# A transformer block on eight cores: stages reordered, stick-breaking weights as products of sigmoids, first loads cut by input part

**Profile.** The page is one execution under the profiler, slowest core; times in us unless marked ns, Lnnn a source line. Parts: engine busy times, 40 slices in busy tenths (PEclk is TensorE's granted clock), DMA queues, the critical chain, the costliest instruction groups (busy, mean ns, idle before and its releaser), DMA issues.

```text
span 541.6 us, 6017 instructions; the slowest of 8 cores (531.5 to 541.6 us)
## 1 busy us (share of the span) xinstructions
PE 503.1 (93%) x2352; PEld 417.3 (77%) x2352; DVE 363.1 (67%) x366; ACT 286.7 (53%) x321; POOL 0.2 (0%) x4
## 2 busy tenths in 40 slices
PE   0999899999999999995959899999999999999995
PEld 0887688888888888863757789978888778888884
DVE  2873982317875453668495978699755788788683
ACT  3825454345654204652443544576654796666653
POOL 0000000000000000000000000000000000000000
PEclk9989999999889999996979959988989998888899
DMA  8840001839792000032000584879995779999901
GB/s 239 305 127 1 1 0 27 285 116 322 261 299 90 0 1 1 12 144 77 2 0 1 189 250 150 266 235 301 326 300 166 223 225 324 333 349 350 342 22 39
DMA packets 13564, 90.72 MB, mean 168 GB/s; under 512 B 1632, under 2 KB 1888, under 8 KB 3040
## 3 DMA queue, kind: packets, MB, share of 16 engines
q1 hardware_dynamic: 12816, 88.63, 49.8%
q10 hardware_dynamic: 720, 1.70, 1.0%
HBM read 89.81 MB, written 0.52 MB: 167 GB/s over the span
## 4 chain that ended last, share of the span: by engine, by line
PE 80%; DVE 9%; issue 6%; ACT 3%; DMA 2%; ACTq 0%; SPq 0%; DVEq 0%
PE ps L325 44%; PE ps L312 16%; PE ps L765 6%; PE ps L544 3%; DVE W_lo L815 3%; DMA x_raw<-x_t 2%; PE ps L523 1%; DVE el L1058 1%; PE ps L522 1%; PE ps L439 1%; PE ps L533 1%; PE ps L468 1%; PE ps L338 1%; PE ps L693 1%; DVE Kb L818 1%
## 5 line engine op out<-in xcount | busy, mean ns | idle before, releaser
L815 DVE TENSOR_TENSOR W_lo<-raw,W_hi 128x2048 fp32r<-128x2048 f32 x78 | 176.7, 2286 | 51.8 <-ACT W_hi L1276 51.4
L1276 ACT ACTIVATE W_hi<-raw 128x2048 fp32r<-128x2048 f32 (+1 forms) x77 | 144.8, 1891 | 74.5 <-PE ps L325 45.1
L325 PE MATMUL ps<-W_hi,X_hi 128*128 128x512 f32 x184 | 75.1, 408 | 2.4 <-DVE fx L860 2.4
L325 PE MATMUL ps<-W_hi,X_lo 128*128 128x512 f32 x184 | 73.5, 399 | 0.0
L325 PE MATMUL ps<-W_lo,X_hi 128*128 128x512 f32 x184 | 73.2, 398 | 0.0
L312 PE MATMUL ps<-X_hi,W_hi 128*128 128x512 f32 x128 | 44.0, 427 | 19.6 <-DVE X_lo L840 12.9
L312 PEld LDWEIGHTS ps<-X_hi,W_hi 128*128 128x128 f32 x128 | 25.1, 203 | 26.2 <-issue 21.6
L325 PEld LDWEIGHTS ps<-W_hi,X_hi 128*128 128x128 f32 x184 | 35.7, 194 | 9.5 <-DVE fx L860 2.8
L312 PE MATMUL ps<-X_lo,W_hi 128*128 128x512 f32 x128 | 42.1, 412 | 0.0
L312 PE MATMUL ps<-X_hi,W_lo 128*128 128x512 f32 x128 | 41.8, 409 | 0.0
L325 PEld LDWEIGHTS ps<-W_hi,X_lo 128*128 128x128 f32 x184 | 35.7, 194 | 7.7
(11 more groups left out here) (228 smaller groups left out, 841.3 us busy)
## 6 DMA issues: line engine op xcount, KB each, us to landing
raw<-weights SPq DMA_DIRECT2D x79, 1024.0 KB, 8.1
x_raw<-x_t SPq DMA_DIRECT2D x3, 1024.0 KB, 12.1
raw<-weights SPq DMA_DIRECT2D x2, 512.0 KB, 8.3
x_raw<-x_t SPq DMA_DIRECT2D x2, 512.0 KB, 9.0
mask<-constants ACTq DMA_DIRECT2D x1, 512.0 KB, 3.6
X<-x_own ACTq DMA_DIRECT2D x1, 512.0 KB, 4.8
gfin<-g_final_rows ACTq DMA_DIRECT2D x1, 512.0 KB, 5.9
out_own<-X SPq DMA_DIRECT2D x2, 256.0 KB, 2.4
```

Source lines behind the costliest of these rows:

```text
L325: mm = pe.matmul(bank, a(kx + k), w, start=(first and k == 0 and n == 0), stop=(last and k == 3 and n == 2), skip_group_check=True)
L815: dve.tensor_tensor(W_lo[s][:], raw[RAW_SLOT[u]][:], W_hi[s][:].bitcast(F32), ALU.subtract).then_inc(sem["lo_dve"], 1)
L1276: return act.activation(dst, src, func, **kw)
```

**Timings so far.**

| | before |
|---|---|
| median of 3 runs | 536.13 us (535.18 to 536.85) |
| profiled execution, slowest core (7) | span 541.6 us |
| spans of the 8 cores in it | 531.5 to 541.6 us |
| TensorE busy | 503.1 us (93%) |
| VectorE busy | 363.1 us (67%) |
| ScalarE busy | 286.7 us (53%) |
| DMA | 90.72 MB, mean 168 GB/s |
| TensorE's mean granted clock, core 7 | 0.914 |

**Task.**

```python
h = rms_norm(x, g_mix)                                   # 1024 tokens x 1024
q_a, f_a, i_a, o_a, q_b, k_b, v_b = split(h @ w_in)      # each 512 wide
# HGRN-2 mixer: 4 heads of 128, a gated linear recurrence
f = lb + (1 - lb) * sigmoid(f_a); k = 1 - f
S_t = f_t * S_(t-1) + k_t (x) i_t;  o_t = silu(q_t) . S_t
y_a = rms_norm(o) * silu(o_a)
# stick-breaking attention: 8 heads of 64, causal (key_pos < q_pos)
z = q_b k_b^T / 8
log_rest = where(causal, log_sigmoid(-z), 0)
between = reversed_cumsum(log_rest) - log_rest
y_b = where(causal, exp(log_sigmoid(z) + between), 0) @ v_b
gate_a, gate_b = split(sigmoid(h @ w_gate))
x = x + (gate_a * (y_a @ w_proj_a) + gate_b * (y_b @ w_proj_b)) @ w_out
x = x + cross_attention(rms_norm(x), rms_norm(mem))      # 4 heads of 256, 256 memory tokens
x = x + swiglu(rms_norm(x), w_ffn_in, w_ffn_out)         # D_FF 2816
return rms_norm(x, g_final)
```

**Modification.**

- The stream begins with the forget gate's weights, loaded in six pieces, each ahead of the input part that it goes with. Three heads are computed for one input part (k) at a time, with the products of the low halves last; the fourth head follows, in banks of its own.
- The order of the stages: forget gate, attention's values, own queries, attention's keys with the attention of the eight heads, HGRN values with its levels and the gates, and then the keys of the memory in one block. The own queries of HGRN and its output gate lie among the attention's keys.
- The keys are scaled by R (the reciprocal norm of each token) once, as they leave PSUM, and no longer once in every head's scores. The causal mask is added by TensorE, as a product of the identity with negm.
- The weight of a key is sigmoid(z) times the product of sigmoid(-z) over the keys between, by a scan that multiplies, in place of Exp, Ln, prefix sum and Exp. One ScalarE instruction takes the whole turned matrix, of which VectorE took half.
- The diagonal of HGRN's scores is taken in the last of the 7 levels, and the eighth one goes.
- From unit 25 on, 7 raw buffers are used in turn, where there were 6. Most units ahead of it use two raw buffers, and six gate units use W place 1 one after the other.

The diff, cut to its core:

```diff
-U_MEM = 20
-U_K, U_KM, U_WA, U_WB, U_OUT, U_XQ, U_XO, U_FFN = 21, 23, 27, 29, 31, 36, 43, 47
+U_F, U_V, U_QB, U_K0, U_QA, U_K1, U_G, U_I, U_GATE, U_MEM = 0, 2, 4, 6, 7, 9, 10, 12, 14, 22
+U_KM, U_WA, U_WB, U_OUT, U_XQ, U_XO, U_FFN = 23, 27, 29, 31, 36, 43, 47
 U_VM = (35, 40, 41, 42)
 
 FFN = ([("in", 0, 0), ("in", 1, 0), ("in", 0, 1), ("in", 1, 1), ("in", 2, 0), ("out", 0), ("in", 2, 1), ("out", 1)]
...
-RAW_SLOT = ([0, 1, 0, 1] + [8, 0, 1, 9, 0, 1, 8, 6, 7, 0, 1, 6, 7, 0] + [1, 6, 0, 1, 0, 1, 0]
-            + [(2, 3, 4, 5, 0, 1)[(u - 25) % 6] for u in range(25, UNITS)])
-W_SLOT = ([0, 1, 0, 1] + [(2, 0, 1)[(u - 4) % 3] for u in range(U_QB, U_V)] + [1, 0, None, 1, 0, 1, 4, 0, 1, 4, 0, 1, 4]
+RAW_SLOT = ([0, 1, 6, 0, 1, 0, 1, 0, 1, 0, 1, 0, 1, 0] + [1, 0] * 4 + [6, 1, 0]
+            + [(2, 3, 4, 5, 0, 1, 6)[(u - 25) % 7] for u in range(25, UNITS)])
+W_SLOT = ([0, 1, 2, 0, 1, 1, 2, 1, 1, 0, 1, 1, 2, 0] + [1] * 6 + [2, 1, None, 0, 2, 1, 0, 2, 1, 4, 0]
           + [(2, 3, 0, 1, 4)[(u - 31) % 5] for u in range(31, UNITS)])
 
-HI_BY = ["dve" if u in (1, 2, 3) else "act" for u in range(UNITS)]
...
+F_PIECES = [(0, 384), (384, 768), (768, 1536), (1536, 2048), (2048, 3200), (3200, 4096)]
+F_PIECE_OF = (0, 1, 2, 2, 3, 4, 4, 4)
+def f_column(h, k):
+    if h < 3:
+        return (k * 384 if k < 5 else 2048 + (k - 5) * 384) + h * P
+    return 1920 if k == 0 else 3200 + (k - 1) * P
...
-            begin(U_F)
-            first_forget(1, 0, 2)
-            for k in range(2, KT):
-                for h in range(2):
-                    mm = first_forget(h, k, k + 1)
-                    if k == KT - 1:
-                        tick(mm, f"f{h}")
-            begin(U_F + 1)
-            forget(2, 0, 4)
-            pe.wait_ge(sem["x_sq"], KT - 1)
-            pe.wait_ge(sem["ones_made"], 1)
-            for c in range(2):
-                mm = pe.matmul(ps[:, 6 + c, :], ones[:], SQ[:, c * HALF:(c + 1) * HALF], start=True, stop=True)
-            mm.then_inc(sem["norm0_pe"], 1)
-            tick(forget(2, 4, KT), "f2")
+            def forget(h, k, n):
+                w, x = ((F_hi, X_hi), (F_lo, X_hi), (F_hi, X_lo))[n]
+                c = f_column(h, k)
+                for bank, cols in halves(2 * h):
+                    mm = pe.matmul(bank, w[:, c:c + P], x[:, k, cols], start=(k == 0 and n == 0), stop=(k == KT - 1 and n == 2),
+                                   skip_group_check=True)
+                return mm
...
+            for k in range(KT - 1):
+                pe.wait_ge(sem["f_hi"], F_PIECE_OF[k] + 1)
+                pe.wait_ge(sem["x_hi"], k + 1)
+                for n in range(3):
+                    if n == 1:
+                        pe.wait_ge(sem["f_lo"], F_PIECE_OF[k] + 1)
+                    elif n == 2:
+                        pe.wait_ge(sem["x_lo"], k + 1)
+                    for h in range(3):
+                        forget(h, k, n)
+                if k == 5:
+                    pe.wait_ge(sem["x_sq"], KT - 1)
+                    pe.wait_ge(sem["ones_made"], 1)
+                    for c in range(2):
+                        mm = pe.matmul(ps[:, 6 + c, :], ones[:], SQ[:, c * HALF:(c + 1) * HALF], start=True, stop=True)
+                    mm.then_inc(sem["norm0_pe"], 1)
+            pe.wait_ge(sem["x_hi"], KT)
...
+            pe.wait_ge(sem["f_hi"], len(F_PIECES))
+            pe.wait_ge(sem["f_lo"], len(F_PIECES))
             pe.wait_ge(sem["r_ready"], 1)
-            for t in range(8):
-                mm = pe.matmul(ps[:, 6, t:t + 1], SQ[:, t * P:(t + 1) * P], ones[:, 0:1], start=True, stop=True)
-            mm.then_inc(sem["norm0_pe"], 1)
-            pe.wait_ge(sem["f_left"], 1)
-            tick(forget(3, 0, KT), "f3")
+            for k in range(KT):
+                for n in range(3):
+                    mm = forget(3, k, n)
+                if k == 3:
+                    pe.wait_ge(sem["f_left"], 1)
+                    for t in range(8):
+                        own_sum = pe.matmul(ps[:, 1, t:t + 1], SQ[:, t * P:(t + 1) * P], ones[:, 0:1], start=True, stop=True)
+                    own_sum.then_inc(sem["norm0_pe"], 1)
+            tick(mm, "f3")
...
             pe.wait_ge(sem["f_left"], 3)
-            token_tiles("i", U_I, {0: lambda: turn_keys(0), 1: lambda: turn_keys(1), 5: lambda: turn_keys(2), 7: lambda: turn_keys(3)})
-            def own_unit(u):
-                b = (u - U_QB) // 2
-                begin(u)
-                if u % 2 == 0:
-                    if b < 2:
-                        pe.wait_ge(sem["i_left"], 6 - b)
-                    elif b < 5:
-                        pe.wait_ge(sem["q_left"], b - 1)
+            for t in range(4):
+                token_tile("v", t, 0)
+            turn_keys(0)
+            token_tile("v", 0, 1)
+            turn_keys(1)
+            token_tile("v", 1, 1)
+            pe.wait_ge(sem["f_left"], 4)
+            own_unit(U_QB, 0, 6)
+            token_tile("v", 2, 1)
+            token_tile("v", 3, 1)
+            own_unit(U_QB + 1, 1, 6)
+            for t in range(4, 8):
+                token_tile("v", t, 0)
+                if t == 5:
+                    pe.wait_ge(sem["q_left"], 1)
+                    turn(7, qbtok, 4, "qbT_pe")
+            turn_keys(2)
+            token_tile("v", 4, 1)
+            token_tile("v", 5, 1)
+            turn_keys(3)
+            token_tile("v", 6, 1)
+            token_tile("v", 7, 1)
...
+            def scores(h):
+                pe.wait_ge(sem["kb_ready"], 2 * (h // 2 + 1))
+                if h == 0:
+                    pe.wait_ge(sem["kdT_done"], HEADS)
+                    pe.wait_ge(sem["qb_ready"], 2)
+                    pe.wait_ge(sem["rounded"], 2)
+                else:
+                    pe.wait_ge(sem["sn_made"], h)
+                for c in range(2):
+                    cols = slice(c * HALF, (c + 1) * HALF)
+                    pe.matmul(ps[:, c, :], qb_hi[:, h, :], Kb[h % 2][:, cols], start=True, stop=False, skip_group_check=True)
+                    mm = pe.matmul(ps[:, c, :], qb_lo[:, h, :], Kb[h % 2][:, cols], start=False, stop=(c == 1), skip_group_check=True)
+                    if c == 0:
+                        pe.matmul(ps[:, 0, 0:P], ident_r[:], negm_r[:], start=False, stop=True, skip_group_check=True)
+                mm.then_inc(sem["z_pe"], 1)
+            def turn_a(h):
+                pe.wait_ge(sem["a_done"], h + 1)
+                if h:
+                    pe.wait_ge(sem["aT_evac"], h)
+                else:
+                    pe.wait_ge(sem["qb_ready"], 2)
+                for c in range(8):
+                    mm = pe.transpose(ps[:, 6 + c // 4, (c % 4) * P:(c % 4 + 1) * P], sp[h % 2][:, c * P:(c + 1) * P], ident[:])
+                mm.then_inc(sem["aT_pe"], 1)
...
+            keys(0, 0, 4)
+            pe.wait_ge(sem["v_left"], 7)
+            own_unit(U_QA, 0, 4)
+            keys(1, 0, 1)
+            scores(0)
+            keys(1, 1, 2)
+            scores(1)
+            keys(1, 2, 4)
+            turn_a(0)
+            own_unit(U_QA + 1, 1, 4)
+            values(0)
+            turn_a(1)
+            keys(2, 0, 1)
             pe.wait_ge(sem["q_left"], 2)
-            turn(7, qtok, 4, "qaT_pe")
-            for u in range(U_GATE, U_V):
-                own_unit(u)
+            turn(4, qtok, 4, "qaT_pe")
+            values(1)
+            scores(2)
+            keys(2, 1, 2)
+            scores(3)
+            keys(2, 2, 4)
+            turn_a(2)
+            pe.wait_ge(sem["qT_ready"], 1)
+            own_unit(U_G, 0, 4)
+            values(2)
+            turn_a(3)
+            keys(3, 0, 1)
+            values(3)
+            scores(4)
+            keys(3, 1, 2)
+            scores(5)
+            keys(3, 2, 4)
+            turn_a(4)
+            own_unit(U_G + 1, 1, 4)
+            values(4)
+            turn_a(5)
...
+            pe.wait_ge(sem["kn_made"], 4)
+            token_tile("i", 0, 0)
+            values(5)
+            scores(6)
+            token_tile("i", 1, 0)
+            scores(7)
+            pe.wait_ge(sem["q_left"], 3)
+            token_tile("i", 2, 0)
+            turn_a(6)
+            pe.wait_ge(sem["sn_made"], SB_HEADS)
+            own_unit(U_GATE, 0, 1)
+            values(6)
+            turn_a(7)
+            token_tile("i", 3, 0)
+            own_unit(U_GATE + 1, 1, 1)
+            values(7)
+            token_tile("i", 0, 1)
+            pe.wait_ge(sem["aT_evac"], SB_HEADS)
+            level_scores(0)
+            token_tile("i", 1, 1)
+            level_scores(1)
+            token_tile("i", 2, 1)
+            level_scores(2)
+            token_tile("i", 3, 1)
+            level_scores(3)
+            pe.wait_ge(sem["yb_made"], 1)
+            own_unit(U_GATE + 2, 0, 5)
+            token_tile("i", 4, 0)
+            level_scores(4)
+            token_tile("i", 5, 0)
+            level_scores(5)
+            own_unit(U_GATE + 3, 1, 5)
+            token_tile("i", 6, 0)
+            level_scores(6)
```

(179 more changed lines are left out.)

847 lines of the change are left out of this document (368 added, 479 removed).

**Effect.** The kernel now needs 6.3% less time.

| | before | after |
|---|---|---|
| median | 535.96 us (535.18 to 536.85, 4 runs) | 502.29 us (500.4 to 503.31, 4 runs) |
| ratio | 1 | 0.937 (95% interval 0.9344 to 0.9396) |

In some executions the cores of a die show a lower granted clock than in most and the time is longer; times and ratios here leave such executions out, and the first profile of the kernel before (541.6 us) was taken in one.

The account below looks back on a forecast made before the run. The prediction took TensorE to bound the kernel nearly everywhere. Gains of 3 + 2 + 14 + 4 = 23 us, against 3 us of new waits and 2 us of clock, gave 18 us net: 536 to 518 us, range 508 to 530.

Parts of the forecast that it names:

- The start: Kernel's start: first product needs only the input's high halves, behind a smaller first weight piece; 3 us off in all.
- the forget gate's eviction: Forget gate: TensorE's 2.4 us wait for an eviction goes, as four heads have four pairs of banks; 2 us.
- Attention: Attention: two gaps of together 12.7 us and 2.6 us for the keys' low halves; 14 of 15.3 us won.
- The clock: Attention: a gap costs some 3 us more of low clock in the products behind it; 4 us won.
- the matrix work: TensorE throughout: the change keeps the same three products per weight tile, with no gain counted.
- Denser work: Whole kernel: the clock falls more often under denser work, 2 us against the gain.
- New short waits: TensorE: new short waits, single-buffered weight places for the gates above all, 3 us against the gain.
- The last stages: End of the kernel: keeps the gain, as attention ends well ahead and loads run further ahead; no separate size.
- The sum: Whole kernel: 3 + 2 + 14 + 4 = 23 us, against 3 and 2 us; net gain 18 us.

Follow-up runs that it names:

- second profile: The kernel before, unchanged, run again for one more profile: 535.83 us.

**Why the prediction was wrong: the direction right, the forecast gain about half of the measured one.**

**The main cause of the measured gain is in the attention: TensorE no longer waits there for a low half that VectorE makes late in its fixed list, and no longer runs long stretches at half clock behind such waits.** The kernel before had two gaps of together 12.7 us there, and the kernel after has neither. By the traces of core 7 (the second profile of the kernel before, and the kernel after) the last product starts 31.4 us earlier. Of that, as a sum from the steps between the starts of products, 4.2 us is the earlier first product, 10.6 us less idle time behind it (24.3 to 13.7 us), 10.9 us less time beyond the usual step of each kind of product (23.3 to 12.4 us), and 5.8 us shorter usual steps (462.9 to 457.1 us); the usual step is the median of its kind. With the product form of the weights alone, in the old order, the kernel took 527.4 us (ratio 0.982, 9.5 us off), with as much idle time as before (24.0 us on core 7) and 17.6 us beyond the usual steps in place of 23.3. How the rest divides between the new order and the shorter chain is open, and the smaller parts of the change (one scaling of the keys, the mask by TensorE, the eighth level) were not taken out one by one. With the new order and everything else, but a chain of Exp, Ln, prefix sum and Exp, it took 530.0 us (ratio 0.990), but that kernel had 16 more loads of ScalarE's function table than the kernel after, 1.28 us each, and the kernel before has no such load between Exp and Ln.

The timeline of VectorE in the kernel before shows the list that TensorE's 6.6 us gap (243.8 to 250.5 us, first profile, core 7) waited for (start us, us, line, operation, what it writes and reads):

```profile
240.39 1.22 DVE L1057 SCALAR_TENSOR_TENSOR el<-zs,el 128x1024 f32<-128x1024 f32 x1
241.65 2.29 DVE L1058 TENSOR_TENSOR_SCAN el<-ones,el 128x1024 f32<-128x1024 f32 x1
243.97 1.23 DVE L1059 TENSOR_TENSOR zs<-zs,el 128x1024 f32<-128x1024 f32 x1
245.23 2.81 DVE L818 TENSOR_TENSOR Kb<-ps,Kb 64x512 fp32r<-64x512 f32 x4
248.07 2.29 DVE L815 TENSOR_TENSOR W_lo<-raw,W_hi 128x2048 fp32r<-128x2048 f32 x1
```

The low half of the next keys' weights is the last of them, ready at 250.4 us; TensorE goes on at 250.5. The 6.1 us gap ends in the same way, with a low half for the memory's keys (ready at 277.3 us, TensorE at 277.4, second profile, core 4). VectorE was at work for 12 us without a break, and a share of 67% over the whole span says nothing of that. In the kernel after a head costs two passes, and the low half of the keys' second weight unit is made ahead of the heads (core 2):

```profile
128.53 4.49 DVE L846 TENSOR_TENSOR W_lo<-raw,W_hi 128x2048 fp32r<-128x2048 f32 x2 [0.58 <-ACT W_hi L1316]
133.48 2.29 DVE L1000 TENSOR_TENSOR_SCAN sn<-sn,ones 128x1023 f32<-128x1023 f32 x1 [0.46 <-ACT sn L1316]
135.81 1.22 DVE L1003 TENSOR_TENSOR sp<-sp,sn 128x1023 f32<-128x1023 f32 x1
```

With this one operation put back behind the first two heads, a gap of 4.2 us returned, the 12 products behind it took 4.42 us in place of 2.74, and the time rose by 4.5 us (ratio 0.9454 against 0.937).

Where the time went, by kind of product: for each product on TensorE the time from its start to the start of the next, summed from the traces of core 7 (the kernel before in the second profile, at 531.1 us, and the kernel after at 499.6 us). An idle gap counts with the product ahead of it, so the 6.6 us gap stands with the keys and the 6.1 us gap with the turns.

| kind of product on TensorE | before us | after us | difference |
|---|---|---|---|
| ahead of the first product | 14.2 | 10.0 | -4.2 |
| forget gate and keys | 103.0 | 92.3 | -10.7 |
| scores | 15.6 | 8.6 | -7.0 |
| turns of the weights | 13.5 | 6.4 | -7.1 |
| product with the values | 17.6 | 13.8 | -3.8 |
| products with the memory | 54.1 | 49.9 | -4.2 |
| token tiles, own queries and gates | 130.8 | 133.5 | +2.7 |
| HGRN output, turn of y_a | 2.1 | 7.3 | +5.2 |
| products with weights, projections to the end | 141.9 | 139.9 | -2.0 |
| all other | 32.0 | 31.7 | -0.3 |
| last product starts at | 524.8 | 493.4 | -31.4 |

Point by point:

- *The start was to give 3 us, the forget gate's eviction 2 us.* Right in kind and near in size: the first product starts 4.2 us earlier on this core (12.9 and 9.5 us in the two profiles shown), since it no longer waits for the low half and for 512 KB of weights ahead of the input, and the 2.4 us wait for the eviction is gone.
- *Attention was to give 14 of its 15.3 us of idle time.* Near: the two gaps and the two waits for the keys' low halves are gone, and one wait of 1.4 us for the first head's scores has come.
- *The clock was to give 4 us there, and the matrix work was to stay the same. These are the steps that failed.* Attention was to fall by 18 us in all. Forget gate and keys, scores, turns, values and memory together fell by 32.8 us, of which 2.4 belong to that eviction: some 30 us.
- *The first missed part, a term put at nothing: products of 64 rows.* In the kernel before, the low product of each head's scores ran over 64 rows of the array. Such a product starts 0.43 us ahead of the next one, where a full one starts 0.23 us ahead, and the product in front of it loses time too. The change fills the other 64 rows with zeros. With the 64 rows put back alone the kernel took 506.8 us (ratio 0.948 against 0.937), and the scores 14.0 us in place of 8.6, so this was worth 5.4 of the 5.8 us by which the usual steps got shorter: 0.34 us for each of the 16 products, or 0.17 us for each change of rows. The Trainium skill, page TensorEngine Tiling (Array Packing), section Key Properties, says that changing the tiling mode "drains the TensorE". The trace agrees, with that time at each change.
- *The second missed part, a term too small: the clock.* The forecast allowed 4 us for it, and took 2 back for denser work; the time beyond the usual steps fell by 10.9 us. It had the right mechanism, low clock behind a gap, but took its price, 3 us, from the products directly behind the first gap; the largest part lay at the last heads (the third row below: 0.43 x 20 = 9 us). In the second profile of the kernel before, on core 4, the stretches behind the first gap and around the second, and that of the last heads, look like this (busy TensorE, weight loads, VectorE, ScalarE, GpSimd, granted clock, DMA share, GB/s):

```profile
250.00:270.00 20.00, 19.21 (x80) 14.69 (x81) 10.72 (x12) 5.46 (x5) 0.00 (x0) 0.86 0.15 54
270.00:290.00 20.00, 13.89 (x75) 12.11 (x74) 17.59 (x16) 8.13 (x11) 0.00 (x0) 0.83 0.00 0
...
310.00:330.00 20.00, 19.87 (x84) 16.37 (x85) 15.26 (x16) 9.08 (x9) 0.00 (x0) 0.57 0.74 263
```

  From 310 to 330 us TensorE counts as busy for 19.87 us and runs mostly at 0.50 of its clock, which is 1.2 GHz of 2.4. Ahead of that it had waited for VectorE and the keys' low halves. Its chain has the same 16 products with a head's values at both levels (start us, us, what):

```profile
264.13 1.73 PE ps L544 x16
...
312.99 3.60 PE ps L544 x16
```

  By its mean clock, core 7 of the kernel before missed 0.033 x 531.1 = 18 us of full clock in that profile, and core 7 of the kernel after 0.013 x 499.6 = 6 us. That is 11 us less, part of it in gaps where it costs nothing. The kernel after has such a stretch too, among the memory's keys:

```profile
290.00:310.00 20.00, 16.57 (x120) 16.28 (x119) 12.09 (x13) 6.38 (x11) 0.00 (x0) 0.83 1.00 331
```

  A list of waits shows the gaps, but not this time, since the engine counts as busy in it. The Trainium skill, page TensorE: Matmul & The Clock Gate, Part 1, says that the array's clock is halved after idle time and released by activity; the trace agrees, with 12 products in 4.42 us behind a gap of 4.2 us, where 12 later ones took 2.74 us. The product form alone shows the clock's part nearly by itself, as it left the idle time as it was: 5.7 us less beyond the usual steps on core 7.
- *Denser work was to cost 2 us of clock.* It did not: the clock is 1.00 in the last 120 us, in which TensorE is busy for 112.2 us and DMA at 0.74. The first profile of the kernel before has stretches at 0.81; its second profile, with a time of 535.8 us, has none. The Trainium skill, page TensorE: Matmul & The Clock Gate, Part 1, tells of a third state at 13/16 of the clock once three cores of a die run dense products. The first profile's 0.81 is that figure, but TensorE is busy for over 90% of the span in the kernel after and in the second profile of the kernel before as well, and neither shows it. So the measurements decide: the rule does not foretell these runs, and 0.81 is no part of the gain.
- *New short waits were to cost 3 us, by the gates' single weight place above all.* They cost more: 17.7 us of idle time went on core 7 (15.3 in attention, 2.4 for the eviction) and the total fell by 10.6, so some 7 us are new. None of the longer ones is a wait for the gates' weights. By the table 5.2 us lie around the block output and the turn of y_a, 3.4 of it one wait for kmem, and 2.7 us in the token tiles, own queries and gates, with 2.1 us of waits for the HGRN levels. That took a part of the gain back and is no reason for the miss.
- *The last stages were to keep the gain, as the loads run further ahead.* They keep it and add 2.0 us. With six raw buffers in turn in place of seven the kernel took 504.7 us (ratio 0.9403), and this stretch 1.6 us more.
- *The sum.* On core 7 idle time, start included, was to give 16 us net and gave 14.8; the clock was to give 2 net and gave 10.9; the matrix work was to give nothing and gave 5.8. So the forecast of the idle time was near, with too little for the start and too little against it for the new waits, and the miss is in the other two.

**What to carry to other kernels.**

Where engines work through fixed lists, read a gap from the list of the engine that ends it, and ask what stands ahead of the awaited operation: moved behind two heads again, one such operation cost 4.5 us. Count what low clock costs in stretches that count as busy too, by the granted clock beside the time of the same group of products elsewhere. Give products on TensorE their full 128 rows, with zeros if need be, when their neighbours have 128. After a change in the order of ScalarE's functions, count its table loads before you read the time: here 16 more came with a run that was meant to test the order alone.

**What the runs showed of the hardware that was not expected.**

- A float32r product of 64 rows by 512 columns between products of 128 rows starts 0.43 us ahead of the next one; with 128 rows, half of them zeros, it is 0.23 us. With the steps beside it, 64 rows cost 0.34 us a product more.
- The same kernel showed a granted clock of 0.81 in long stretches in one execution (541.6 us) and none in another (534.0 us), without an edit.
- TensorE can count as busy for 19.87 of 20 us at a mean granted clock of 0.57, so a busy share says nothing of the clock.
- Exp and Ln on ScalarE can follow each other without a table load, as in all heads of the kernel before, or with a load of 1.28 us between each two, as in three of four pairs of heads of one run.
